# Opening stage of a streaming encoder step: tokens loaded in four groups, high and low parts written from the accumulator, first weights split in the same stage

**Trace summary.** The page is one execution under the profiler, slowest core; times in us unless marked ns, Lnnn a source line. Parts: engine busy times, 40 slices in busy tenths (PEclk is TensorE's granted clock), DMA queues, the critical chain, the costliest instruction groups (busy, mean ns, idle before and its releaser), DMA issues. The chain is left out here.

```text
span 4113.7 us, 61089 instructions
## 1 busy us (share of the span) xinstructions
PE 3526.5 (86%) x26603; PEld 3211.0 (78%) x26603; DVE 2033.5 (49%) x2978; ACT 891.8 (22%) x1664; POOL 109.2 (3%) x51
## 2 busy tenths in 40 slices
PE   7988589878999999989977777787666899999996
PEld 7977279767999999979964444554445899999996
DVE  4416765546323232452126788988866532322235
ACT  1006311122101010120024444443322220101011
POOL 0010000001000000110000000000000100000001
PEclk9998589988999999989976788888778899999998
DMA  3110000011111111122200000002111111111111
GB/s 99 47 31 33 5 4 4 33 50 28 47 42 47 42 46 44 45 75 74 69 23 1 1 1 1 1 1 51 40 66 31 31 42 47 42 47 42 47 43 48
DMA packets 245728, 151.04 MB, mean 37 GB/s; under 512 B 33701, under 2 KB 239930, under 8 KB 244698
## 3 DMA queue, kind: packets, MB, share of 16 engines
q1 hardware_dynamic: 244504, 146.92, 12.0%
q10 hardware_dynamic: 962, 0.20, 0.0%
HBM read 127.08 MB, written 19.79 MB: 36 GB/s over the span
## 5 line engine op out<-in xcount | busy, mean ns | idle before, releaser
L239 PE MATMUL psum<-rounded,rounded 128*128 128x364 f32 x13464 | 2271.9, 330 | 65.9 <-DVE rounded L320 31.1
L239 PEld LDWEIGHTS psum<-rounded,rounded 128*128 128x128 f32 x13464 | 2256.0, 189 | 76.1 <-issue 64.4
L786 ACT ACTIVATE arena<-psum 128x1092 f32<-128x1092 f32 x64 | 69.3, 1083 | 1194.2 <-PE psum L239 1194.2
L800 DVE CAST rounded<-arena 128x1092 fp32r<-128x1092 f32 x64 | 46.7, 729 | 529.4 <-ACT arena L789 529.4
L2132 PE MATMUL psum<-arena 128*128 128x128 f32 (+2 forms) x1424 | 240.1, 323 | 63.4 <-ACT arena L2199 58.8
L2132 PEld LDWEIGHTS psum<-arena 128*128 128x128 f32 (+1 forms) x1424 | 215.2, 231 | 89.6 <-issue 43.8
L225 DVE TENSOR_TENSOR rounded<-arena,rounded 128x1024 fp32r<-128x1024 f32 x187 | 274.5, 1468 | 6.5
L1554 PE MATMUL psum<-arena 64*64 64x64 f32 x8160 | 256.9, 220 | 23.8 <-POOL arena L1738 12.5
L1554 PEld LDWEIGHTS psum<-arena 64*64 64x64 f32 x8160 | 246.3, 136 | 35.3 <-DVE arena L1691 18.2
L223 DVE CAST rounded<-arena 128x1024 fp32r<-128x1024 f32 x187 | 131.0, 700 | 244.2 <-PE psum L239 230.0
L2363 DVE MAX8 arena<-arena 128x8 f32<-128x384 f32 (+6 forms) x224 | 246.1, 1099 | 3.9
(11 more groups left out here) (231 smaller groups left out, 2590.9 us busy)
## 6 DMA issues: line engine op xcount, KB each, us to landing
arena<-in_w_ff_up SPq DMA_DIRECT2D x128, 256.0 KB, 3.2
arena<-in_w_ff_down SPq DMA_DIRECT2D x128, 256.0 KB, 3.0
arena<-in_w_in_odd SPq DMA_DIRECT2D x44, 256.0 KB, 3.2
arena<-in_w_in_even SPq DMA_DIRECT2D x40, 256.0 KB, 3.4
x_kept<-arena SPq DMA_DIRECT2D x2, 4368.0 KB, 12.5
arena<-x_kept SPq DMA_DIRECT2D x2, 4368.0 KB, 13.2
arena<-in_x_prompt SPq DMA_DIRECT2D x1, 4096.0 KB, 18.8
arena<-in_cache_c_v SPq DMA_DIRECT2D x4, 1024.0 KB, 7.7
```

Of the source, the lines that this page charges most:

```text
L239: last = nc.tensor.matmul(m.ps[:, out:out + TB], rounded(m, w)[:, k, :], rounded(m, x(k))[:, b * TB:(b + 1) * TB], start=(k == 0 and n == ...
```

**Starting point.**

| what | value |
|---|---|
| median of 3 runs | 4119.67 us (4119.44 to 4125.68) |
| span of the profiled execution | 4113.7 us (one execution of its own; the times above are runs without it) |
| PE busy | 3526.5 us, 86% |
| DVE busy | 2033.5 us, 49% |
| ACT busy | 891.8 us, 22% |
| matmuls of the split products, L239 | 13464, 2271.9 us |
| first transposition of the tokens starts | 20.15 us |
| last transposition of the first block starts | 32.34 us |
| first matmul of `project_even` starts | 40.95 us |

**Computes.**

```python
xp, xs = x_prompt, x_sample            # (1, 1024, 1024), (1, 64, 1024), float32
# layer 0, even_mix, for both groups:
p = x @ w_in                           # w_in: 1024 x 2560
qa, ka, va, pb = split_cols(p, EVEN_SPLIT)
# pb is then mixed with its row of the token before: pb + (prev - pb) * mu
```

**Modification.**

- The tokens are loaded tile by tile and waited for in four groups (1, 2, 3 and 3 tiles of the nine), behind the 128 columns of the constants that hold the identity. The other constants are loaded last on the same queue.
- In `start`, ScalarE writes the high part of each turned tile from the accumulator (`raised`), then VectorE the low part from the accumulator and the high part (`moved`). The copy to `m.x` and the splitting by feature tile in `project_even` are gone.
- The first four pieces of weights are loaded in `start`, and VectorE splits the first piece there.
- `even_loads` is the former `loads` of `project_even`; the ring is begun ahead of `start`. `join` and the store of `x_kept` go by a new name of the same memory.

```diff
--- before.py
+++ after.py
@@ -169,6 +169,8 @@
 def rounded(m, ap):
 
 
+    if ap.dtype == F32R:
+        return ap
     size, over = math.prod(ap.shape[1:]), (m.arena_at // 4 + ap.offset) % 8
     key = (ap.offset, size)
     if key not in m.rounded:
@@ -370,9 +372,11 @@
 
 def join(m, pool, joined):
 
-    high = m.high.rearrange("p (k t) -> p k t", k=8)
+    high, low = rounded(m, m.high.rearrange("p (k t) -> p k t", k=8)), rounded(m, m.x)
+    whole = m.nc.alloc_sbuf_tensor_at("x_joined", [128, 8 * T], F32, offset=m.arena_at + 4 * m.x_at)
+    m.x_whole = whole[:, :]
     for k in range(8):
-        m.nc.gpsimd.tensor_tensor(m.x[:, k, :], rounded(m, m.x[:, k, :]), rounded(m, high[:, k, :]), ALU.add)\
+        m.nc.gpsimd.tensor_tensor(whole[:, k * T:k * T + T], low[:, k, :], high[:, k, :], ALU.add)\
             .then_inc(joined, 1)
 
 
@@ -395,16 +399,22 @@
 EVEN_TILES = list(range(4, 16)) + [18, 19, 16, 17, 0, 1, 2, 3]
 
 
-def project_even(m):
-
-
+def even_loads(m, u, slot):
+
+    w = weight_view(m.io["w_in_even"][0])
+    tile = EVEN_TILES[u]
+    if tile < 4:
+        return grouped_columns(slot, w, 0, tile)
+    at = {16: 512, 17: 640, 18: 2304, 19: 2432}.get(tile, 256 + 128 * tile)
+    return halves(slot, w[:, :, at:at + 128])
+
+
+def project_even(m, ring):
 
     nc, io = m.nc, m.io
-    w = weight_view(io["w_in_even"][0])
     p = m.p
     tiles = len(EVEN_TILES)
-    ring = m.linears.begin(m.ring, 2, tiles, tiles)
-    high = m.high.rearrange("p (k t) -> p k t", k=8)
+    high, low = rounded(m, m.high.rearrange("p (k t) -> p k t", k=8)), rounded(m, m.x)
     at = m.ring + RING
     diff = m.arena[:, at:at + 2 * T].rearrange("p (s t) -> p s t", s=2)
     edge = m.arena[:, at + 2 * T:at + 2 * T + 28].rearrange("p (k e) -> p k e", e=2)
@@ -416,19 +426,13 @@
     last_turned, last_moved = nc.alloc_semaphore("b_last_turned"), nc.alloc_semaphore("b_last_moved")
     stored = nc.alloc_semaphore("b_shift_stored")
 
-    def loads(u, slot):
-        tile = EVEN_TILES[u]
-        if tile < 4:
-            return grouped_columns(slot, w, 0, tile)
-        at = {16: 512, 17: 640, 18: 2304, 19: 2432}.get(tile, 256 + 128 * tile)
-        return halves(slot, w[:, :, at:at + 128])
-
     with nc.Block() as block:
 
         @block.sync
         def _(sp):
-            for u in range(tiles):
-                ring.load(sp, 0, u, True, lambda slot: loads(u, slot))
+            for u in range(SLOTS, tiles):
+                ring.load(sp, 0, u, True, lambda slot: even_loads(m, u, slot))
+            sp.wait_ge(m.consts_loaded, 16)
             sp.wait_ge(last_moved, 1)
             for n, out in enumerate(("b_shift_p", "b_shift_s")):
                 sp.dma_start(io[out][0, 0, 0].rearrange("(k p) -> k p", p=128), lastr[14 * n:14 * n + 14, :])\
@@ -440,16 +444,15 @@
             for u in range(tiles):
                 if u >= 2:
                     pe.wait_ge(ring.freed, ring.tiles + u - 1)
-                ready = (lambda k: pe.wait_ge(ring.x_split, ring.operands + k + 1)) if u == 0 else None
-                ring.multiply(pe, 0, u, lambda k: high[:, k, :], lambda k: m.x[:, k, :], ready)
+                if u == 0:
+                    pe.wait_ge(ring.x_split, ring.operands + 8)
+                ring.multiply(pe, 0, u, lambda k: high[:, k, :], lambda k: low[:, k, :])
                 if u == shifts + 2:
                     pe.wait_ge(S.sem, S.done(0, f"edge{shifts - 1}"))
                     nc.tensor.transpose(bank(m, 3)[0:28, 0:128], lastc, m.c("ident")).then_inc(last_turned, 1)
 
         @block.scalar
         def _(act):
-            for k in range(8):
-                nc.scalar.activation(rounded(m, high[:, k, :]), m.x[:, k, :], ACT.Copy).then_inc(ring.x_high, 1)
             for u in range(tiles):
                 act.wait_ge(ring.used, ring.pieces + u + 1)
                 nc.scalar.activation(blocks(p[:, EVEN_TILES[u], :]), linear_out(m, u % 2), ACT.Copy)\
@@ -473,12 +476,8 @@
                                                op0=ALU.mult, op1=ALU.add).then_inc(*S.step(f"mixed{j}"))
 
             for u in range(tiles):
-                ring.split(dve, 0, 0, u, True)
-                if u == 0:
-                    for k in range(8):
-                        dve.wait_ge(ring.x_high, ring.operands + k + 1)
-                        nc.vector.tensor_tensor(rounded(m, m.x[:, k, :]), m.x[:, k, :], rounded(m, high[:, k, :]),
-                                                ALU.subtract).then_inc(ring.x_split, 1)
+                if u:
+                    ring.split(dve, 0, 0, u, True)
                 if 0 <= u - 2 < shifts:
                     shift(u - 2)
             dve.wait_ge(last_turned, 1)
@@ -944,18 +943,25 @@
 
 
 
-def start(m):
+def start(m, ring):
+
+
+
     nc, io = m.nc, m.io
+    high = rounded(m, m.high.rearrange("p (k t) -> p k t", k=8))
+    low = rounded(m, m.x)
     natural = m.arena[:, m.work:m.work + 9 * D].rearrange("p (t d) -> p t d", t=9)
     rows = m.arena[:, m.work + 9 * D:m.work + 9 * D + 128]
-    consts = nc.alloc_semaphore("consts_loaded")
+    consts = m.consts_loaded = nc.alloc_semaphore("consts_loaded")
     params = nc.alloc_semaphore("params_loaded")
-    prompt = nc.alloc_semaphore("prompt_loaded")
-    sample = nc.alloc_semaphore("sample_loaded")
+    groups = [range(0, 1), range(1, 3), range(3, 6), range(6, 9)]
+    tokens = [nc.alloc_semaphore(f"tokens_loaded{g}") for g in range(len(groups))]
+    padded = nc.alloc_semaphore("tokens_padded")
     sinks = m.sinks_loaded = nc.alloc_semaphore("sinks_loaded")
     cleared = nc.alloc_semaphore("rows_cleared")
     turned = nc.alloc_semaphore("turned")
     moved = nc.alloc_semaphore("turned_moved")
+    raised = nc.alloc_semaphore("tokens_high")
     by_rows = [("mu", io["mu_b"], 14), ("w0", io["w0_b"], 4), ("a0", io["a0_b"], 4), ("kk", io["k_k_b"], 4),
                ("ka", io["k_a_b"], 4), ("lnxg", io["lnx_g_b"], 4), ("lnxb", io["lnx_b_b"], 4),
                ("subln", io["subln_g_c"], 1)]
@@ -963,10 +969,17 @@
 
         @block.sync
         def _(sp):
-            sp.dma_start(m.const, io["consts"][:, 0:m.nconst]).then_inc(consts, 16)
-            sp.dma_start(natural[:, 0:8, :], io["x_prompt"][0].rearrange("(t p) d -> p t d", p=128))\
-              .then_inc(prompt, 16)
-            sp.dma_start(natural[0:TS, 8, :], io["x_sample"][0]).then_inc(sample, 16)
+            assert CONST["ident"][0] == 0
+            sp.dma_start(m.const[:, 0:128], io["consts"][:, 0:128]).then_inc(tokens[0], 16)
+            for g, held in enumerate(groups):
+                for t in held:
+                    if t < 8:
+                        sp.dma_start(natural[:, t, :], io["x_prompt"][0, t * 128:t * 128 + 128])\
+                          .then_inc(tokens[g], 16)
+            sp.dma_start(natural[0:TS, 8, :], io["x_sample"][0]).then_inc(tokens[3], 16)
+            for u in range(SLOTS):
+                ring.load(sp, 0, u, True, lambda slot: even_loads(m, u, slot))
+            sp.dma_start(m.const[:, 128:], io["consts"][:, 128:m.nconst]).then_inc(consts, 16)
 
         @block.scalar
         def _(act):
@@ -988,30 +1001,45 @@
             for v, name in enumerate(("lam_q1_c", "lam_k1_c", "lam_q2_c", "lam_k2_c")):
                 act.dma_start(m.lam_in[:, v, :], io[name].partition_broadcast(128).rearrange("p a h -> p (a h)"))\
                    .then_inc(sinks, 16)
+            for t in range(9):
+                n = 128 if t < 8 else TS + T - TE
+                act.wait_ge(turned, t + 1)
+                nc.scalar.activation(high[:, :, t * 128:t * 128 + n],
+                                     m.ps[:, (t % 2) * 1024:(t % 2) * 1024 + 1024]
+                                     .rearrange("p (k t) -> p k t", k=8)[:, :, 0:n], ACT.Copy).then_inc(raised, 1)
             act.wait_ge(sinks, 16 * 5)
+
+        @block.gpsimd
+        def _(pool):
+            nc.gpsimd.memset(natural[TS:TS + T - TE, 8, :], 0.0).then_inc(padded, 1)
 
         @block.vector
         def _(dve):
             nc.vector.memset(m.om, 0.0)
             nc.vector.memset(rows, 0.0).then_inc(cleared, 1)
-            nc.vector.memset(m.x[:, :, TE:T], 0.0)
             for t in range(9):
-                n = 128 if t < 8 else TS
-                dve.wait_ge(turned, t + 1)
-                nc.vector.tensor_copy(m.x[:, :, t * 128:t * 128 + n],
-                                      m.ps[:, (t % 2) * 1024:(t % 2) * 1024 + 1024]
-                                      .rearrange("p (k t) -> p k t", k=8)[:, :, 0:n]).then_inc(moved, 1)
+                n = 128 if t < 8 else TS + T - TE
+                cols = slice(t * 128, t * 128 + n)
+                dve.wait_ge(raised, t + 1)
+                nc.vector.tensor_tensor(low[:, :, cols], m.ps[:, (t % 2) * 1024:(t % 2) * 1024 + 1024]
+                                        .rearrange("p (k t) -> p k t", k=8)[:, :, 0:n], high[:, :, cols], ALU.subtract)\
+                    .then_inc(moved, 1)
+            dve.wait_ge(moved, 9)
```

(26 more changed lines are left out.)

**Estimate beforehand.** The prediction took a chain ahead of the first product, then TensorE, to bound the kernel. First matmul near 29.5 us plus 12.8 us ends piece 0 near 42.3, 13.1 us earlier: 4119.7 - 13.1 = 4106.6 us, range 4101.5 to 4112.

**Outcome.** About level: a run takes 0.17% less time than it did.

| | before | after |
|---|---|---|
| median | 4119.64 us (22 runs, 4112.31 to 4125.93) | 4111.84 us (22 runs, 4104.65 to 4120.14) |
| ratio | | 0.9983, 95% interval 0.9976 to 0.9989: 7.0 us less (4.5 to 9.9) |
| profiled execution | span 4113.7 us | 4120.14 us, span 4118.1 us |
| first transposition of the tokens | 20.15 us | 5.10 us |
| first matmul of piece 0 | 40.95 us | 32.31 us |

The change made the kernel faster by 7 to 8 us; 13.1 us had been predicted. Medians and ratios here are of executions in the fast state; in the first set of experiments two executions of the kernel before, of 4681.94 and 11592.02 us, are left out. The profiled execution of the changed kernel is 8.3 us above its own median.

The account below looks back on a forecast made before the run.

Parts of the forecast that it names:

- From piece 0 on TensorE sets the pace, so piece 0's end is what counts: First product onward: pieces follow 12.0 us apart on TensorE, so the gain is piece 0 ending 13.1 us earlier.
- ScalarE's small loads and table hold back the first high part: Opening stage: ScalarE issues small loads until 9.5 us, then loads its table in 1.28 us; first high part near 10.8 us.
- Two tiles take 3.7 us a round: Opening stage: per tile TensorE 1.1 us, ScalarE about 1.05, VectorE about 1.23; with hand-overs 3.7 us for two tiles.
- strongest way to no gain: TensorE at half clock through opening (1.9 us a tile) and piece 0, late token loads: 4118 us; within 0.2% given 0.14.
- Piece 0 takes 12.8 us: First piece of the projection: partly at half clock after TensorE idles about 4 us, so 12.8 us, ending near 42.3 us.
- waits for low parts: Piece 0 before the change: its 14.5 us were said to hold 2.5 us of these waits and of the clock.
- the end of the stage: From the short last tile, done near 26.5 us, through memsets, weight split and parameter copy to first matmul near 29.5 us.
- the gain of over 0.2%: Whole kernel time: faster by over 0.2% was given 0.83, within 0.2% 0.14, slower 0.03.
- Nothing downstream gets longer: After piece 0: no later work lengthens, since the pieces behind wait for TensorE alone; the full 13.1 us reaches the total.

**Why the prediction was right in direction and too large.**

**The main cause of the measured outcome.** The change gains 7.0 us (interval 4.5 to 9.9 us) because the tokens and the first weights arrive early and are worked on in groups: the first of the 20 pieces of the projection (piece 0) leaves the accumulator at 46.70 us instead of 55.44. With the early loads alone, and the split of the tokens left as it was, it left at 42.83 us and the kernel took 4108.98 us in one set of runs (by the ratio 16 us less than the kernel before, 10 to 22) and 4106.97 us in another (12 us less, 7 to 17). With the whole change but a single wait for all tokens it left at 52.23 us. The tokens carry it: with the early loads alone their last copy ended 11.8 us earlier, and the early weights gave about 1.4 us. The split of the tokens straight from the accumulator, which the change makes beside it, gives nothing here: piece 0 leaves 2.6 to 3.9 us later with it. The gain stays short of the predicted 13.1 us because TensorE turned the tokens at its slow rate through nearly all of the opening stage and then ran part of piece 0 at the half clock: with its idle time filled by extra transpositions piece 0 left at 41.54 us. That kernel as a whole took 4114.87 us, though, 6.6 us less than the kernel before by the ratio and so no less than the changed one. That the whole time would follow is therefore not shown.

**"From piece 0 on TensorE sets the pace, so piece 0's end is what counts": right.** Pieces are 12.0 us apart in both kernels, and the lead of 8.7 us at piece 0 is 8.6 us at 806 us of the trace.

**"ScalarE's small loads and table hold back the first high part": right, short by 1.0 us.** The high part of the first token tile was predicted to start at 10.8 us and started at 11.81, because ScalarE's loads were issued until 10.5 us and not until 9.5. With these loads issued by the sync engine the first high part started at 7.09 us and piece 0 left 6.2 us earlier.

**"Two tiles take 3.7 us a round": wrong, and the largest miss.** In a round each half of the accumulator is filled by TensorE, which turns a tile of 128 tokens, and then read by ScalarE (high part) and VectorE (low part). The round took 4.3 to 4.4 us, and from the first high part to the last low part 17.7 us went by instead of 15.7. The term for turning a tile was taken as 1.1 us, from a row of the kernel before that holds tiles 4 and 5 and stands behind four tiles turned nearly without a break. The first tile of that kernel had been slow as well (nine transpositions in 1.85 us). In the changed kernel a tile took 1.97 us alone and 3.67 us for two, up to tile 7. With TensorE's waits filled by idle work a tile took 1.10 us from the second tile on and the round 3.47 us. The waits lengthen the slow time but don't fix its end: tiles were quick from tile 6 on in a second profile of the same program, and from tile 4 on with a single wait for all tokens, with waits of 0.5 to 0.8 us before each. The prediction had named this as its strongest way to no gain (TensorE keeps the half clock at 1.9 us a tile) and then left it out of the likeliest case. The column of the granted clock hid it: it shows 1.00 in these stretches, though the same eight transpositions take up to 1.97 us in them. The Trainium skill, "TensorE: Matmul & The Clock Gate", section "What's actually happening", says that the default state is throttled and that activity releases it; the trace agrees, with 1.97 us for the first tile and 1.10 us for the second once the gap between them was filled.

**"Piece 0 takes 12.8 us": wrong by 1.6 us.** It took 14.4 us, as much as before (14.5 us). The prediction put part of the 2.5 us that piece 0 took over the usual 12.0 in the kernel before down to waits for low parts, which the change takes away. TensorE was busy through all of that piece, and by estimate the clock alone makes up the 2.5 us (14.49 us at a mean granted 0.83), so there was nothing to take away. In the changed kernel TensorE had done nothing for 4.2 us, and the clock was granted at 0.50 for the 3.7 us from 32.3 us on, then at a mean of 0.86 over the next 4.0 us. With that wait filled by transpositions the granted clock stayed at 1.00 and piece 0 took 12.3 us.

**The sum.** 1.0 (late start) + 2.0 (rounds) - 0.2 (the end of the stage took 2.8 us instead of 3.0) + 1.6 (piece 0) = 4.4 us, which is 13.1 less 8.7. Beyond this the measured 7.0 us differ from 8.7 us by less than the interval. A second set of runs of the changed kernel gave 10.3 us (5.8 to 14.4); piece 0 was 10.0 us earlier in its profile. The 7.0 us are 0.17% of the time, so the gain of over 0.2% that was thought likeliest didn't come out clearly (interval 0.11 to 0.24%).

**"Nothing downstream gets longer": right until 806 us of the trace, open behind it.** The profiled execution lost 3.0 us at the end of the recurrent mixer and 8.5 us in the attention of layer 1, in untouched code, with equal counts of instructions and a lower granted clock. The first stage was 61.3 us again in the next profile of the same kernel, so its loss isn't the change's. The attention was 695.1 us in that profile, between the 698.4 us of the first and the 689.9 us of the kernel before. It took 698.2 to 698.5 us in three variants that keep the split from the accumulator (a single wait for all tokens, TensorE kept busy, the small loads moved off ScalarE), and 693.2 and 693.8 us with the early loads alone. So a cost of the change there is likely, against the prediction's "nothing"; what makes it stays open.

**What to carry to other kernels.**

Size a term of TensorE from a row at the same point of the work, with the same idle time around it, as the new code will have: here the same transpositions took 1.1 us a tile behind four tiles of steady work and up to 2.0 us for the first tile of every kernel, though the granted clock was shown as 1.00 for both. When loads can start early, test them alone before the work behind them is merged: putting ScalarE between TensorE and VectorE on a double-buffered accumulator turned a pipeline paced by one engine (1.2 us a tile) into a round of three (2.2 us a tile, 1.7 with TensorE quick). And look at what else the newly needed engine issues: with 19 small loads moved off ScalarE piece 0 left 6.2 us earlier, 4.7 us of it because the first high part started so much earlier. What such a lead is worth in the whole time needs runs of its own: the lead of 13.9 us at piece 0 with TensorE kept busy came out as 6.6 us.

**What the runs showed of the hardware.**

- The column of the granted clock shows 1.00 from the start of the execution on, also while eight transpositions take 1.97 us instead of 1.09. In the changed kernel it first falls below 1.00 in the wait that follows the opening stage (a mean of 0.76 from 28.2 to 32.2 us); the duration of a known instruction is the surer sign.
- Transpositions alone bring TensorE to its quick rate and hold it: with only transpositions of the identity as filling, tiles were turned in 1.1 us from the second on and the granted clock was 1.00 for all of piece 0. Without filling the slow tiles were eight in one profile of the changed kernel and six in the other, four with a single wait for all tokens and three with the small loads off ScalarE. The Trainium skill, "TensorE: Matmul & The Clock Gate", section "Part 4: PE-mode transpose", says that the full clock doesn't engage for transpose mode. The trace differs for these float32 transpositions, which the profile lists as MATMUL: eight of them take 1.97 us for the first tile and 1.09 us later, and the measurement decides here.
- ScalarE's table load stands right ahead of its first activation, at 10.52 us, when loads are issued before it, and at 0.74 us when they are not. It took 1.28 us in both, and in the first the activation followed within 0.02 us of its end.
- A stage of untouched code took 61.3 us or 64.25 us in two profiles of the same program, for two programs, and 58.2 to 59.7 us in three variants. A difference of 3 us in one pair of profiles of this kernel says nothing by itself.
